# Seven block products for the second FFN's input product: a two-layer hybrid backbone on one core

## The chip, the cores and the metric

One core of one Trainium2 chip runs the whole kernel in one launch. The metric is device time in microseconds (us), lower is better: the median of the runs shown. The profile is of one further execution. Engines: TensorE (PE; its weight loads are listed as PEld), VectorE (DVE), ScalarE (ACT), GpSimd (POOL) and SyncE (SP), which issues most of the loads and stores.

## The reference, cut to what matters

Two layers over 512 latent and 256 context tokens of width 1024. Layer 0 mixes with gated DeltaNet and Mamba-2 SSD, layer 1 with differential attention and multi-head latent attention. Each layer ends in a SwiGLU FFN; only the latent tokens are returned, so layer 1's FFN runs on 512 tokens, layer 0's on 768.

```
D_MODEL = 1024; SEQ = 512; CTX_LEN = 256; FFN_HIDDEN = 2816
def swiglu(h, w_in, w_out):
    gate, up = jnp.split(h @ w_in, 2, axis=-1)
    return (jax.nn.silu(gate) * up) @ w_out
```

Here h is the RMS-normalised stream, scaled and shifted by the condition, w_in is 1024 x 5632 and w_out 2816 x 1024. The result, times a gate of the condition, is added to the stream. All tensors are float32.

## The kernel before, in words

**Three matmuls for one.** Each float32 operand is split into a high part (a copy rounded by the output type fp32r) and a low part (operand minus high part). A product is high x high + high x low + low x high: three matmuls per 128 x 128 block of weights, in `product` (L549, matmuls on L561 to L563). ScalarE makes the high parts of weights (`hi_slab`, L530, into `Wh`), POOL the low parts (`lo_slab`, L538, into `Wl`).

**Slabs.** Weights come from memory in slabs of up to 2048 columns, 1 MB, in two halves (`load_slab`, L507), into two buffers `raws`; `Wh` and `Wl` also have two each. A slab is loaded when the low parts of the slab two before are made. An input slab of an FFN ("fi" stages) holds the gate and the up columns of one hidden chunk of 128; an output slab ("fo" stages) holds two of the eight output chunks for the hidden chunks of a group. The 22 hidden chunks are worked off in groups: input slabs of a group, Silu and multiply into a hidden tile, output product of the group, added into the stream `xT` by `residual` (L3077).

**Layer 1's FFN before** has groups of 8, 8 and 6 chunks. PE runs `pe_wide` (L573): per slab the gate chunk and the up chunk, each 8 blocks x 3 matmuls of 512 columns. ACT applies Silu to the gate (L2103), DVE multiplies by the up part (L3256), ACT copies the high part (`Gh`, L2108), DVE subtracts the low part (`Gl`, L3259). The first slab of the first group runs in two halves of 256 tokens, because the norm of the tokens arrives in halves.

**Layer 0's FFN before** has groups of 2, 4, 4, 4, 4 and 4 chunks. The group of two runs as above. In the others each input slab is a 2 x 2 block matrix (halves of the 1024 rows; gate and up) times a 2 x 2 block matrix of tokens (halves of the 1024 rows; halves of the 768 tokens), made with seven block products instead of eight:
- `dve_tokens` and `dve_token_lows` (L3158, L3151) make four sums of token blocks once per FFN, ACT their high parts (`act_tokens`, L2060).
- `dve_sums` (L3181; L3190 to L3199) makes four sums of a slab's weight blocks, each 128 x 512; one is written over a block of `raws`.
- `act_piece` (L2045) and `pool_piece` (L2522, L2529) make the high and low parts of the seven weight pieces, 128 x 512 each.
- `pe_seven` (L1465) runs products 0 to 6, each 4 blocks x 3 matmuls of 384 columns, into PSUM banks 0, 1, 2, 3, 0, 2, 3. Product 4 waits until ACT has copied bank 0 away (`st_m1`), products 5 and 6 until DVE has made its second and fourth sum from banks 2 and 3 (`st_u`).
- `dve_seven` (L3202) adds the products into gate and up, `act_seven` (L2067) does the Silus and the hidden tile's high part, and the pieces of the slab after this one.
- `pe_fo` (L672) starts the output product with the first two output chunks over all hidden chunks but the last, and only then waits for the last one's low part.

The order on each engine is written out by hand in these functions; engines wait for one another by semaphores. In `dve_seven` the first three weight sums of the next slab come ahead of the sums of this slab's products, the fourth between them:

```
                if more:
                    dve_sums(dve, x + 1, (0, 1, 2))
                if x == 0:
                    dve.wait_ge(sig("t_lo"), past("t_lo") + 8)
                dve.wait_ge(sig("st_m1"), past("st_m1") + x + 1)
                dve.wait_ge(sig("st_done"), past("st_done") + 5 * x + 2)
                nc.vector.tensor_tensor(gate_sum, first_sum, ps[:, 1, 0:HALF], ALU.add).then_inc(sig("st_u"), 1)
```

Layer 0's FFN also carries other work of DVE and ACT (`dve_late`, `act_late`: later layers' condition vectors, L2694, L2698, L2042).

Of the kernel before, what the change touches and what calls it, by code (L numbers as in the profile page):

```python
# [10 lines left out]
KD = D // P  # L11
# [103 lines left out]
def schedule():  # L115

    table, slab, use, chunk = {}, 0, 0, 0
    stages = [("in0", 26, 1), ("out0", 8, 0)]  # L120
    for layer in (0, 1):
        if layer:
            stages += [("qk1", 8, 1), ("lat1", 4, 1), ("dv1", 4, 1), ("uq1", 6, 1), ("ukv1", 8, 1), ("out1", 8, 0)]
        for g, n in enumerate(GROUPS[layer]):
# [90 lines left out]
def slabs(a):  # L215
# [18 lines left out]
    for layer in range(2):  # L234
        fi, fo = by_row(a["ffn_w_in"][layer]).reshape(P, KD, 2, HIDDEN), by_row(a["ffn_w_out"][layer])
        for g, n in enumerate(GROUPS[layer]):
            c0 = sum(GROUPS[layer][:g])
# [32 lines left out]
def build(nc, a, out, scr):  # L270
# [21 lines left out]
    with whole:  # L292
# [52 lines left out]
        with ExitStack() as st:  # L345
# [18 lines left out]
            with ExitStack() as s2:  # L364
                Gh, Gl = tile(s2, "Gh", [8, T], f32r), tile(s2, "Gl", [8, T], f32r)
                sgb = [tile(s2, f"sgb{j}", [T]) for j in range(2)]
                hdb = [tile(s2, f"hdb{j}", [T]) for j in range(2)]
# [149 lines left out]
        def width(n, i):  # L517
# [6 lines left out]
            for l in (0, 1):  # L524
                for g, m in enumerate(GROUPS[l]):
# [146 lines left out]
        def pe_fo(pe, grp, first, n):  # L672

            n0, ns, u0, c0 = S[f"fo0{grp}"]

            def chunk(k, **more):
# [3 lines left out]
                        rhs=lambda c, t0, t1: (G0h[:, c, t0:t1], G0l[:, c, t0:t1]), k=n, w=T, **more)  # L680
# [10 lines left out]
        def pe_fo_split(pe):  # L691

            n0, ns, u0, c0 = S["fo05"]
            first, n = sum(GROUPS[0][:5]), GROUPS[0][5]
# [733 lines left out]
        FIRST = S["fi01"][0]  # L1428

        def slab_of(x):  # L1430

            return S[f"fi0{x // 4 + 1}"][0] + x % 4
# [21 lines left out]
        def token_sum(b, j):  # L1454

            return late_sum if (b, j) == (1, 3) else spare[j]

        def seven_tokens(q, k):

            if q in (1, 2, 3):  # L1460
                return tuple(t[:, k, :] for t in Tb[q - 1])
            c, t0 = {0: (k, 0), 4: (4 + k, 0), 5: (k, HALF), 6: (4 + k, HALF)}[q]
            return Hh[:, c, t0:t0 + HALF], Hl[:, c, t0:t0 + HALF]

        def pe_seven(pe, grp):  # L1465

            n0, ns, u0, c0 = S[f"fi0{grp}"]
            for s in range(ns):
                x = 4 * (grp - 1) + s
                for q, bank in enumerate(SEVEN):  # L1470
                    if q < 6:
                        pe.wait_ge(sig("st_lo"), past("st_lo") + (6 * x + (q if s else HI_ORDER.index(q)) + 1))
# [10 lines left out]
                    if x == 0 and q in (1, 2, 3, 5):  # L1483
                        pe.wait_ge(sig("t_lo"), past("t_lo") + (8 if q == 5 else 6))
                    h, l, o = piece(Wh, q), piece(Wl, q), ps[:, bank, 0:HALF]
                    for k in range(4):
                        at = slice(P * k, P * k + P)
                        th, tl = seven_tokens(q, k)
# [5 lines left out]
        def pe_ffn(pe, layer, w):  # L1494
            hh, hl = (H1h, H1l) if layer else (Hh, Hl)
            gh, gl = (Gh, Gl) if layer else (G0h, G0l)
# [563 lines left out]
        def act_tokens(act, b, js):  # L2060

            for j in js:
                dst = Hh[:, 2 * b:2 * b + 2, HALF:T] if j == 3 else Tb[j][0][:, 2 * b:2 * b + 2, :]
                act.wait_ge(sig("t_b"), past("t_b") + 8 * b + (6, 3, 5, 8)[j])
                nc.scalar.activation(dst, token_sum(b, j), ACT.Copy).then_inc(sig("t_hi"), 1)

        def act_seven(act, grp):  # L2067

            n0, ns, u0, c0 = S[f"fi0{grp}"]
            for s in range(ns):  # L2070
                x = 4 * (grp - 1) + s
                act_late(act, f"fi0{grp}", s // 2, s % 2)
                act.wait_ge(sig("st_done"), past("st_done") + 5 * x + 1)
                nc.scalar.activation(first_sum, ps[:, 0, 0:HALF], ACT.Copy).then_inc(sig("st_m1"), 1)
# [7 lines left out]
                nc.scalar.activation(sg[:, 0:HALF], first_sum, ACT.Silu).then_inc(sig("st_sl"), 1)  # L2082
# [4 lines left out]
                nc.scalar.activation(sg[:, HALF:T], gate_sum, ACT.Silu).then_inc(sig("st_sl"), 1)  # L2087
# [3 lines left out]
                nc.scalar.activation(G0h[:, s, :], hd[:, :], ACT.Copy).then_inc(sig("hid_hi"), 1)  # L2091

        def act_ffn(act, layer, w):
            gh = Gh if layer else G0h
            for grp, n in enumerate(GROUPS[layer]):
                name = f"fi{layer}{grp}"

                def hidden(i, jj, u0):
                    gate, prod = (sgb[jj], hdb[jj]) if layer else (sg, hd)
# [3 lines left out]
                    nc.scalar.activation(in_halves(gate[:, :]) if by_halves else gate[:, 0:w], halved(0) if by_halves else pairbank(0, w),  # L2103
                                         ACT.Silu).then_inc(sig("gemm_evac0"), 1)
                    if not layer:
                        act_tokens(act, jj, (1, 2, 0))
                    act.wait_ge(sig("gemm_evac1"), 2 * i + u0 + jj + 2)
                    nc.scalar.activation(gh[:, ds(2 * i + jj, 1), 0:w], prod[:, 0:w].unsqueeze(1), ACT.Copy)\  # L2108
# [13 lines left out]
                if layer or not grp:  # L2122
                    act_stage(act, name, hidden, begun=(grp == 0))
                else:
                    act_seven(act, grp)
                if (layer, grp) == (0, 5):
                    act_fo_split(act)
                elif layer:
                    act_stage(act, f"fo{layer}{grp}", None, prefetch=grp < 2)
                else:  # L2130
                    def evac(i, jj, u0):
                        if type(i) is int and (i, jj) == (1, 1):
                            for q in (0, 1, 4):
# [398 lines left out]
        def pool_ffn0(pool):  # L2532
            lo_slab(pool, S["fi00"][0] + 1, 0)
            fo = S["fo00"][0]
# [17 lines left out]
        def gpsimd_program(pool):  # L2552
# [29 lines left out]
            pool_ffn0(pool)  # L2582
# [568 lines left out]
        def dve_token_lows(dve, b, js):  # L3151

            for j in js:
                h, l = (t[:, 2 * b:2 * b + 2, HALF:T] for t in (Hh, Hl)) if j == 3 else (t[:, 2 * b:2 * b + 2, :] for t in Tb[j])
                dve.wait_ge(sig("t_hi"), past("t_hi") + 1 + (6 + b if j == 3 else 3 * b + (1, 2, 0).index(j)))
                nc.vector.tensor_tensor(l, token_sum(b, j), h.bitcast(f32), ALU.subtract).then_inc(sig("t_lo"), 1)

        def dve_tokens(dve, b, steps):  # L3158

            def half(c, t0):  # L3160
                return tuple(t[:, c + 2 * b:c + 2 * b + 2, t0:t0 + HALF].bitcast(f32) for t in (Hh, Hl))

            def step(n, after, o, x, y, op, free=None):
                if n not in steps:
                    return
                if after:
                    dve.wait_ge(sig("t_b"), past("t_b") + 8 * b + after)
                if b and free:
                    dve.wait_ge(sig("t_lo"), past("t_lo") + free)
                nc.vector.tensor_tensor(o, x, y, op).then_inc(sig("t_b"), 1)  # L3170
            t = [token_sum(b, j) for j in range(4)]
            step(1, 0, t[1], *half(4, HALF), ALU.add, 1)
            step(2, 0, t[2], *half(0, HALF), ALU.add, 2)
# [7 lines left out]
        def dve_sums(dve, x, js):  # L3181
# [20 lines left out]
        def dve_seven(dve, grp):  # L3202

            n0, ns, u0, c0 = S[f"fi0{grp}"]
            for s in range(ns):
                x = 4 * (grp - 1) + s
# [577 lines left out]
```

## Time and profile before

| what | us |
|---|---|
| median of 3 runs (2739.97 to 2747.77) | 2743.35 |
| the profiled execution | 2744.71 |
| its span, first to last instruction | 2742.9 |
| PE busy in the span | 2550.6 |
| DVE, ACT, POOL busy | 1601.6, 1133.3, 954.9 |

The span is the time between the first and the last instruction that the profile has. Times in the trace are counted from the span's start. A matmul's listed duration includes its way through the array, so consecutive matmuls overlap: what a matmul costs is the distance of two starts. Layer 0's FFN lies at about 1120 to 1610 us, layer 1's at 2369 to 2740.

### The profile page before, as it was taken

To read this page: it belongs to the slowest core of one execution; us is meant where nothing else is said; L and a number is where in the kernel's file an instruction comes from. 1 tells how busy PE (TensorE), PEld (TensorE's weight loads), DVE (VectorE), ACT (ScalarE), POOL (GpSimd) and SP (SyncE) were. 2 spreads that over 40 slices of the span, in tenths; PEclk is the share of its full clock that TensorE was granted. 3 is DMA by queue.
4 is the path that set the end of the run, shared out by engine and by line. 5 is a ranking of instruction groups with operands and counts; after the bars stand their busy time and mean duration, and the time that the engine had idled before them with its cause. 6 is when DMAs were issued, how large, how long until landed. Compare 5 with 4: busy or idle time off the path is not lost.

```text
span 2742.9 us, 41491 instructions
## 1 busy us (share of the span) xinstructions
PE 2550.6 (93%) x15622; PEld 2262.8 (82%) x15622; DVE 1601.6 (58%) x2540; ACT 1133.3 (41%) x2028; POOL 954.9 (35%) x515
## 2 busy tenths in 40 slices
PE   7999999868689999899999999999889999899999
PEld 5999999766575688899999987989678877788887
DVE  4988885466767841877767769632666653411111
ACT  4444432435457531433233335433666664322221
POOL 2222223444536522265455533222200012344443
PEclk9999999979799999999999999999999999999999
DMA  7344455203010031123343423323674312132222
GB/s 278 121 136 130 133 177 201 81 25 127 25 61 33 28 135 62 56 91 131 123 138 131 142 97 108 128 96 116 232 237 131 126 31 72 64 107 93 92 98 86
DMA packets 125278, 307.12 MB, mean 112 GB/s; under 512 B 11840, under 2 KB 40000, under 8 KB 123712
## 3 DMA queue, kind: packets, MB, share of 16 engines
q1 hardware_dynamic: 103088, 258.32, 27.8%
q10 hardware_dynamic: 22032, 46.67, 4.9%
q8 instruction: 103, 1.69, 0.3%
q14 instruction: 55, 0.45, 0.1%
HBM read 249.10 MB, written 55.84 MB: 111 GB/s over the span
## 4 chain that ended last, share of the span: by engine, by line
PE 65%; DVE 13%; issue 12%; ACT 6%; POOL 2%; ACTq 1%; DMA 1%; DVEq 0%; SPq 0%; POOLq 0%
PE ps L561 12%; PE ps L562 12%; PE ps L563 12%; DVE ybuf L2761 4%; PE ps L1489 3%; PE ps L1490 3%; PE ps L1491 3%; PE ps L1390 2%; PE ps L1366 2%; PE ps L1376 2%; ACT prb L2148 2%; POOL Wl L542 1%; DVE ps L2834 1%; DVE Vall L2838 1%; PE ps L1090 1%
## 5 line engine op out<-in xcount | busy, mean ns | idle before, releaser
L542 POOL TENSOR_TENSOR Wl<-raws,Wh 128x2048 fp32r<-128x2048 f32 (+3 forms) x129 | 504.2, 3909 | 1380.0 <-ACT Wh L536 1371.1
L561 PE MATMUL ps<-Hh,Wh 128*128 128x384 f32 (+2 forms) x1152 | 402.0, 349 | 20.8 <-ACT ubuf L1684 11.5
L562 PE MATMUL ps<-Hl,Wh 128*128 128x384 f32 (+2 forms) x1152 | 392.7, 341 | 0.0
L563 PE MATMUL ps<-Hh,Wl 128*128 128x384 f32 (+2 forms) x1152 | 392.6, 341 | 0.0
L536 ACT ACTIVATE Wh<-raws 128x2048 fp32r<-128x2048 f32 (+3 forms) x131 | 209.5, 1600 | 192.9 <-PE ps L563 138.8
L561 PEld LDWEIGHTS ps<-Hh,Wh 128*128 128x128 f32 x1152 | 218.0, 189 | 34.7 <-ACT ubuf L1684 14.0
L3084 DVE SCALAR_TENSOR_TENSOR xT<-ps,mod,xT 128x384 f32<-128x384 f32 (+3 forms) x174 | 84.4, 532 | 276.3 <-PE ps L563 276.3
L562 PEld LDWEIGHTS ps<-Hl,Wh 128*128 128x128 f32 x1152 | 218.0, 189 | 7.0 <-issue 2.6
L563 PEld LDWEIGHTS ps<-Hh,Wl 128*128 128x128 f32 x1152 | 218.0, 189 | 4.8
L2761 DVE SCALAR_TENSOR_TENSOR ybuf<-ubuf,vec,ybuf 128x770 f32<-128x770 f32 x144 | 188.5, 1309 | 42.9 <-ACT ybuf L1690 28.1
L561 PE MATMUL ps<-H1h,Wh 128*128 128x512 f32 (+1 forms) x368 | 141.7, 385 | 4.5 <-DVE H1l L2643 3.4
L2529 POOL TENSOR_TENSOR Wl<-raws,Wh 128x512 fp32r<-128x512 f32 x80 | 116.5, 1467 | 70.6 <-ACT Wh L2058 70.6
L562 PE MATMUL ps<-H1l,Wh 128*128 128x512 f32 (+1 forms) x368 | 140.3, 381 | 0.0
L563 PE MATMUL ps<-H1h,Wl 128*128 128x512 f32 (+1 forms) x368 | 140.3, 381 | 0.0
L561 PE MATMUL ps<-G0h,Wh 128*128 128x384 f32 (+2 forms) x352 | 119.0, 338 | 5.9 <-DVE xT L3084 3.0
L3256 DVE TENSOR_TENSOR hdb<-sgb,ps 128x512 f32<-128x512 f32 x22 | 15.1, 687 | 187.2 <-PE ps L563 187.2
L562 PE MATMUL ps<-G0l,Wh 128*128 128x384 f32 (+2 forms) x352 | 117.8, 335 | 0.0
L563 PE MATMUL ps<-G0h,Wl 128*128 128x384 f32 (+2 forms) x352 | 117.8, 335 | 0.0
L1489 PE MATMUL ps<-Hh,Wh 128*128 128x384 f32 x320 | 107.2, 335 | 1.7 <-issue 1.2
L2673 DVE SCALAR_TENSOR_TENSOR ps<-ada,sil 128x1024 f32<-128x1024 f32 x64 | 95.4, 1509 | 20.9 <-DMA ada<-in_ada 20.0
L1491 PE MATMUL ps<-Hh,Wl 128*128 128x384 f32 x320 | 106.9, 334 | 0.0
L1490 PE MATMUL ps<-Hl,Wh 128*128 128x384 f32 x320 | 106.9, 334 | 0.0
(462 smaller groups left out, 6577.1 us busy)
## 6 DMA issues: line engine op xcount, KB each, us to landing
raws<-in_slabs SPq DMA_DIRECT2D x218, 512.0 KB, 4.6
adl<-in_ada ACTq DMA_DIRECT2D x48, 512.0 KB, 3.6
ada<-in_ada SPq DMA_DIRECT2D x32, 512.0 KB, 4.4
raws<-in_slabs SPq DMA_DIRECT2D x54, 256.0 KB, 3.0
chunks<-obuf ACTq DMA_DIRECT2D x52, 256.0 KB, 3.4
ada<-in_ada SPq DMA_DIRECT2D x8, 1024.0 KB, 4.9
chunks<-obuf ACTq DMA_DIRECT2D x52, 128.0 KB, 3.6
chunks<-uh SPq DMA_DIRECT2D x17, 384.0 KB, 2.3
```

Of the source, the lines that this page charges most:

```text
L536: nc.scalar.activation(Wh[n % 2][:, 0:w], raw[n % 2][:, 0:w], ACT.Copy).then_inc(sig("slab_hi"), 1)
L542: nc.gpsimd.tensor_tensor(Wl[n % 2][:, 0:w], raw[n % 2][:, 0:w], Wh[n % 2][:, 0:w].bitcast(f32), ALU.subtract).then_inc(sig("slab_lo"), 1)
L561: nc.tensor.matmul(o, lhs(c)[0], rhs(c, t0, t1)[0], start=(s == 0), stop=False)
L562: nc.tensor.matmul(o, lhs(c)[0], rhs(c, t0, t1)[1], start=False, stop=False)
L563: last = nc.tensor.matmul(o, lhs(c)[1], rhs(c, t0, t1)[0], start=False, stop=(s == k - 1))
L1489: nc.tensor.matmul(o, h[:, at], th, start=(k == 0), stop=False)
L1490: nc.tensor.matmul(o, h[:, at], tl, start=False, stop=False)
L1491: ins = nc.tensor.matmul(o, l[:, at], th, start=False, stop=(k == 3))
L2529: nc.gpsimd.tensor_tensor(by_k(piece(Wl, q)), source(n, q), by_k(piece(Wh, q)).bitcast(f32), ALU.subtract)\
L2673: nc.vector.scalar_tensor_tensor(banks(4 + 2 * x, 2, D), ada[j][:, 0:D], 1.0, sil[:, x, :], ALU.mult, ALU.mult, accum_out=macc[:, x, j:j + ...
L2761: nc.vector.scalar_tensor_tensor(ybuf[cc][:, 0:770], ubuf[cc][:, k:k + 770], w, ybuf[cc][:, 0:770], ALU.mult, ALU.add).then_inc(sig("conv_ ...
L3084: ins = nc.vector.scalar_tensor_tensor(x, ps[:, 2 * pair + b, at:at + t1 - t0], mod[:, ds(k + c, 1)], x, ALU.mult, ALU.add)
```

## The change

Layer 1's FFN gets layer 0's form: groups of 2, 4, 4, 4, 4 and 4 chunks, and in all but the first group the input product as seven block products of 4 x 3 matmuls, of 256 columns (half of 512 tokens) instead of layer 0's 384. The functions of the seven products take the layer as a parameter; layer 0's calls are as before. The hidden tiles `Gh`, `Gl`, `sgb`, `hdb` of layer 1 go, and layer 0's `G0h`, `G0l`, `sg`, `hd` serve both. The output product runs as `pe_fo` in layer 1 too. ACT's loops over slabs of the other stages stay.

```diff
-GROUPS = ((2, 4, 4, 4, 4, 4), (8, 8, 6))
+GROUPS = (2, 4, 4, 4, 4, 4)
...
+        def width_of(layer):
+
+            return LAT // 2 if layer else HALF
+
+        def normed_of(layer):
+
+            return (H1h, H1l) if layer else (Hh, Hl)
...
-        def pe_seven(pe, grp):
-
-            n0, ns, u0, c0 = S[f"fi0{grp}"]
+        def pe_seven(pe, layer, grp):
+
+            n0, ns, u0, c0 = S[f"fi{layer}{grp}"]
             for s in range(ns):
-                x = 4 * (grp - 1) + s
+                x = 20 * layer + 4 * (grp - 1) + s
...
-                    h, l, o = piece(Wh, q), piece(Wl, q), ps[:, bank, 0:HALF]
+                    h, l, o = piece(Wh, q), piece(Wl, q), ps[:, bank, 0:width_of(layer)]
...
-            for grp, n in enumerate(GROUPS[layer]):
-                if layer or not grp:
-                    pe_wide(pe, f"fi{layer}{grp}", KD, hh, hl, w, r=None if grp else 2 * layer + 1)
+            for grp, n in enumerate(GROUPS):
+                if grp:
+                    pe_seven(pe, layer, grp)
                 else:
-                    pe_seven(pe, grp)
-                first = 22 * layer + sum(GROUPS[layer][:grp])
+                    pe_wide(pe, f"fi{layer}0", KD, *normed_of(layer), w, r=2 * layer + 1)
                 if (layer, grp) == (0, 5):
                     pe_fo_split(pe)
-                elif not layer:
-                    pe_fo(pe, grp, first, n)
                 else:
-                    pe_wide(pe, f"fo{layer}{grp}", n, gh, gl, w, ready=lambda s: pe.wait_ge(sig("hid_lo"), first + s + 1))
+                    pe_fo(pe, layer, grp, 22 * layer + sum(GROUPS[:grp]), n)
...
                     if layer:
-                        return
-                    if jj == 0:
+                        pass
+                    elif jj == 0:
...
-                        act.wait_ge(sig("gemm_done"), S["fo00"][3])
+                    if jj:
+                        act.wait_ge(sig("gemm_done"), S[f"fo{layer}0"][3])
                         for b in range(2):
-                            act_tokens(act, b, (3,))
...
+                            act_tokens(act, layer, b, (3,))
...
-            for grp in range(3):
-                pool_stage(pool, f"fi1{grp}")
-                pool_stage(pool, f"fo1{grp}", prefetch=(grp < 2))
+            pool_ffn(pool, 1)
...
                 for k in range(KD):
-                    residual(dve, c0 + k + 1, k % 2, 0, 5, k, w)
+                    residual(dve, c0 + k + 1, k % 2, layer, 5, k, w)
+                    if grp == 5:
+                        continue
                     if grp:
-                        dve_sums(dve, 4 * grp, range(4) if k == 4 else ())
+                        dve_sums(dve, 20 * layer + 4 * grp, range(4) if k == 4 else ())
```

## Rows read from the trace of the kernel before

**Rows 1.** The page: busy time by engine, and the chain of waits by engine.

```profile
PE 2550.6 (93%) x15622; PEld 2262.8 (82%) x15622; DVE 1601.6 (58%) x2540; ACT 1133.3 (41%) x2028; POOL 954.9 (35%) x515
...
PE 65%; DVE 13%; issue 12%; ACT 6%; POOL 2%; ACTq 1%; DMA 1%; DVEq 0%; SPq 0%; POOLq 0%
```

**Rows 2.** Windows: stretch, length, busy per engine, granted clock, DMA share, GB/s.

```profile
2391.00:2740.00 349.00, 348.52 (x1539) 288.37 (x1538) 47.85 (x68) 83.70 (x75) 143.17 (x32) 1.00 0.28 93
...
2383.00:2387.00 4.00, 3.84 (x16) 3.37 (x15) 4.00 (x11) 2.59 (x6) 0.00 (x0) 0.57 0.62 205
...
1150.00:1156.00 6.00, 3.23 (x17) 2.92 (x18) 5.96 (x11) 4.01 (x6) 2.17 (x2) 1.00 0.00 0
...
1468.00:1483.00 15.00, 15.00 (x88) 15.00 (x87) 12.63 (x20) 6.30 (x12) 10.04 (x7) 1.00 0.43 145
```

**Rows 3.** Timeline of PE, layer 1's FFN: start, duration, what, [idle before].

```profile
2375.07 0.28 PE L561 MATMUL ps<-H1h,Wh 128*128 128x256 f32 x1
...
2378.90 0.28 PE L563 MATMUL ps<-H1h,Wl 128*128 128x256 f32 x1
2382.41 0.39 PE L561 MATMUL ps<-H1h,Wh 128*128 128x256 f32 x1 [3.23 <-DVE H1l L2643]
...
2391.17 0.40 PE L561 MATMUL ps<-H1h,Wh 128*128 128x512 f32 x1
...
2467.36 0.39 PE L561 MATMUL ps<-Gh,Wh 128*128 128x512 f32 x1
```

**Rows 4.** Timeline of PE, layer 0's FFN: first output product, a later group's start.

```profile
1147.46 0.33 PE L561 MATMUL ps<-G0h,Wh 128*128 128x384 f32 x1
...
1155.15 0.44 PE L561 MATMUL ps<-G0h,Wh 128*128 128x384 f32 x1 [2.23 <-POOL Wl L542]
...
1168.92 0.33 PE L1489 MATMUL ps<-Hh,Wh 128*128 128x384 f32 x1
...
1449.75 0.33 PE L1489 MATMUL ps<-Hh,Wh 128*128 128x384 f32 x1
...
1450.79 0.34 PE L1489 MATMUL ps<-Hh,Wh 128*128 128x384 f32 x1
```

**Rows 5.** Timeline of DVE, layer 0's FFN: weight sums.

```profile
1176.98 1.69 DVE L3190 TENSOR_TENSOR sum<-raws 128x512 f32<-128x512 f32 x1 [3.73 <-POOL Wl L2529]
...
1453.20 0.68 DVE L3190 TENSOR_TENSOR sum<-raws 128x512 f32<-128x512 f32 x1
1453.92 1.77 DVE L3193 TENSOR_TENSOR sum<-sum,raws 128x512 f32<-128x512 f32 x1
...
1457.33 0.95 DVE L3199 TENSOR_TENSOR gone<-raws,sum 128x512 f32<-128x512 f32 x1
```

**Rows 6.** Timeline of POOL, same stretch: low parts of weight pieces.

```profile
1451.98 1.28 POOL L2529 TENSOR_TENSOR Wl<-gone,Wh 128x512 fp32r<-128x512 f32 x1
1453.85 1.29 POOL L2529 TENSOR_TENSOR Wl<-raws,Wh 128x512 fp32r<-128x512 f32 x1 [0.59 <-ACT Wh L2058]
1456.44 1.30 POOL L2529 TENSOR_TENSOR Wl<-sum,Wh 128x512 fp32r<-128x512 f32 x1 [1.29 <-ACT Wh L2058]
1457.69 1.75 POOL L2529 TENSOR_TENSOR Wl<-raws,Wh 128x512 fp32r<-128x512 f32 x1
```

**Rows 7.** Groups by line and form, 1160 to 1610 us: count | busy us, mean ns | idle.

```profile
L3234 DVE TENSOR_TENSOR gone<-gone,ps 128x384 f32<-128x384 f32 x20 | 11.0, 552 | 9.2 <-PE ps L1491 9.2
...
L536 ACT ACTIVATE Wh<-raws 128x1024 fp32r<-128x1024 f32 x18 | 19.0, 1057 | 76.1 <-PE ps L563 51.1 <-PE ps L1491 25.0
...
L2087 ACT ACTIVATE sg<-gone 128x384 f32<-128x384 f32 x20 | 10.5, 526 | 17.3 <-DVE gone L3234 16.9
...
L542 POOL TENSOR_TENSOR Wl<-raws,Wh 128x1024 fp32r<-128x1024 f32 x18 | 43.3, 2404 | 93.9 <-ACT Wh L536 93.9
```

**Rows 8.** Groups by line and form, 2391 to 2743 us.

```profile
L3256 DVE TENSOR_TENSOR hdb<-sgb,ps 128x512 f32<-128x512 f32 x22 | 15.1, 687 | 187.2 <-PE ps L563 187.2
...
L2108 ACT ACTIVATE Gh<-hdb 128x512 f32 x14 | 8.9, 633 | 79.5 <-DVE hdb L3256 79.5
```

More of the change, by code:

```diff
@@ L123, in schedule @@
             stages += [("qk1", 8, 1), ("lat1", 4, 1), ("dv1", 4, 1), ("uq1", 6, 1), ("ukv1", 8, 1), ("out1", 8, 0)]
-        for g, n in enumerate(GROUPS[layer]):
+        for g, n in enumerate(GROUPS):
             stages += [(f"fi{layer}{g}", n, 1), (f"fo{layer}{g}", 4, 1)]
@@ L235, in slabs @@
         fi, fo = by_row(a["ffn_w_in"][layer]).reshape(P, KD, 2, HIDDEN), by_row(a["ffn_w_out"][layer])
-        for g, n in enumerate(GROUPS[layer]):
-            c0 = sum(GROUPS[layer][:g])
+        for g, n in enumerate(GROUPS):
+            c0 = sum(GROUPS[:g])
             for s in range(n):
@@ L364, in build @@
             with ExitStack() as s2:
-                Gh, Gl = tile(s2, "Gh", [8, T], f32r), tile(s2, "Gl", [8, T], f32r)
-                sgb = [tile(s2, f"sgb{j}", [T]) for j in range(2)]
-                hdb = [tile(s2, f"hdb{j}", [T]) for j in range(2)]
+                tile(s2, "inner", [1024])
             with ExitStack() as s2:
@@ L524, in width @@
             for l in (0, 1):
-                for g, m in enumerate(GROUPS[l]):
+                for g, m in enumerate(GROUPS):
                     if S[f"fo{l}{g}"][0] <= n < S[f"fo{l}{g}"][0] + 4:
@@ L670, in first_mixed, with pe_fo @@
                     done="gemm_done" if s1 == 16 else None, span=(s0, s1))
-        def pe_fo(pe, grp, first, n):
-            n0, ns, u0, c0 = S[f"fo0{grp}"]
+        def pe_fo(pe, layer, grp, first, n):
+            n0, ns, u0, c0 = S[f"fo{layer}{grp}"]
             def chunk(k, **more):
@@ L693, in pe_fo_split @@
             n0, ns, u0, c0 = S["fo05"]
-            first, n = sum(GROUPS[0][:5]), GROUPS[0][5]
+            first, n = sum(GROUPS[:5]), GROUPS[5]
             def chunk(k, j, **more):
@@ L3166, in step @@
                 if after:
-                    dve.wait_ge(sig("t_b"), past("t_b") + 8 * b + after)
+                    dve.wait_ge(sig("t_b"), past("t_b") + 16 * layer + 8 * b + after)
                 if b and free:
-                    dve.wait_ge(sig("t_lo"), past("t_lo") + free)
+                    dve.wait_ge(sig("t_lo"), past("t_lo") + 8 * layer + free)
                 nc.vector.tensor_tensor(o, x, y, op).then_inc(sig("t_b"), 1)
-            t = [token_sum(b, j) for j in range(4)]
-            step(1, 0, t[1], *half(4, HALF), ALU.add, 1)
-            step(2, 0, t[2], *half(0, HALF), ALU.add, 2)
+            t = [token_sum(layer, b, j) for j in range(4)]
+            step(1, 0, t[1], *half(4, w), ALU.add, 1)
+            step(2, 0, t[2], *half(0, w), ALU.add, 2)
             step(3, 2, t[1], t[1], t[2], ALU.subtract)
@@ L3240, in dve_ffn @@
+                dve.wait_ge(sig("hid_hi"), 2 + 2 * layer + x + 1)
+                nc.vector.tensor_tensor(G0l[:, s, 0:2 * w], hd[:, 0:2 * w], G0h[:, s, 0:2 * w].bitcast(f32), ALU.subtract).then_inc(sig("hid_lo"), 1)
         def dve_ffn(dve, layer, w):
-            gh, gl = (Gh, Gl) if layer else (G0h, G0l)
-            for grp, n in enumerate(GROUPS[layer]):
-                first = 22 * layer + sum(GROUPS[layer][:grp])
+            for grp, n in enumerate(GROUPS):
+                first = 22 * layer + sum(GROUPS[:grp])
@@ L3247, in hidden @@
                     for jj in range(2):
-                        gate, prod = (sgb[jj], hdb[jj]) if layer else (sg, hd)
-                        if not layer:
-                            dve_tokens(dve, jj, range(1, 9) if jj == 0 else range(1, 7))
+                        dve_tokens(dve, layer, jj, range(1, 9) if jj == 0 else range(1, 7))
                         dve.wait_ge(sig("gemm_done"), 4 * i + c0 + 2 * jj + 2)
@@ L3276, in dve_ffn @@
                 n0, ns, u0, c0 = S[f"fo{layer}{grp}"]
[L3277 to L3282 removed]
                 for k in range(KD):
[L3284 removed]
+                    residual(dve, c0 + k + 1, k % 2, layer, 5, k, w)
+                    if grp == 5:
+                        continue
                     if grp:
[L3286 removed]
+                        dve_sums(dve, 20 * layer + 4 * grp, range(4) if k == 4 else ())
                     else:
                         for b, j in {1: ((1, 1), (1, 2)), 3: ((1, 0), (0, 3)), 4: ((1, 3),)}.get(k, ()):
[L3289 to L3290 removed]
+                            dve_token_lows(dve, layer, b, (j,))
+                        dve_sums(dve, 20 * layer, {5: (0,), 6: (1,), 7: (2, 3)}.get(k, ()))
                     if k % 2:
[L3292 removed]
+                        dve_late(dve, f"fo{layer}{grp}", k // 4, k // 2 % 2)
         def dve_qkv1(dve):
@@ L3506, in sp_ffn @@
         def sp_ffn(sp, layer):
-            for grp in range(len(GROUPS[layer])):
+            for grp in range(len(GROUPS)):
                 sp_stage(sp, f"fi{layer}{grp}")
```

193 lines of the change are left out of this document (91 added, 102 removed).

## The prediction

> **What bounds the kernel now.** I read the page's busy table and chain of waits first [rows 1]: TensorE (PE) is busy 93% of the span and leads the chain with 65%. Those are means over all stages, so I then asked for the stretch that the change rewrites, the second FFN from its second slab on (the first of [rows 2]): in 349 us PE is busy 348.5, VectorE (DVE) 48, ScalarE 84, GpSimd (POOL) 143. That stage is pure PE time, with the other engines far from full. So whatever leaves PE there is gained, and whatever makes PE wait is lost at once.
>
> **The change, part by part.** The profiled execution took 2744.7 us (span 2742.9 and 1.8 around it), 1.4 above the median of the runs shown; I take the difference against it and add it to the median, 2743.35.
>
> *1. Fewer columns on PE.* 20 of the 22 input slabs go from 48 matmuls of 512 columns to 84 of 256 (7 products x 4 chunks x 3). Starts at 512 columns: 2467.36 - 2391.17 = 76.19 us for seven slabs [rows 3], 10.88 a slab, 227 ns each. At 256 columns, with a fresh weight load each: 2378.90 - 2375.07 = 3.83 us for 32, 119.7 ns each, not half of 227. 84 x 0.1197 = 10.05. Saved: 0.83 x 20 = **16.5 us**. The output product has the same matmuls (22 x 8 x 3 of 512 columns) in six groups instead of three: nothing.
> By the Trainium skill (TensorE: Matmul & The Clock Gate, "Wait — 56ns, not 53.3ns?") a warm matmul costs its columns at 2.4 GHz plus about 2.5 ns; by that this term would be 48 x 0.216 - 84 x 0.109 = 1.2 us a slab, an estimate of 23 us in all. The rows show some 13 ns above the columns in both sizes, and the measurement decides.
>
> *2. Work that has to fit under a shorter slab.* Each of these slabs brings POOL 7 subtractions of 512 columns for the low weight parts where it had one of 2048; DVE 4 weight sums (three slabs of four do those of the next slab; the first slab's are made in the output product before), 9 adds and multiplies of 256 columns and one low part; ScalarE 7 copies. The first FFN runs just this, 384 wide, so its rows price it. There PE needs 84 x 0.1733 = 14.56 us a slab ((1450.79 - 1449.75)/6 [rows 4]); here it needs 10.05, and the 512-column weight work doesn't shrink.
>
> The row that decides is how POOL and DVE get on [rows 5, 6]. The DVE sum of 1453.92 takes 1.77 us where its neighbour takes 0.68: a POOL subtraction ran from 1453.85 to 1455.14, and the sum ended 0.55 after that. The sum of 1457.33 ended 1458.28, 0.54 after the subtraction of 1456.44 ended; the next subtraction, issued 1457.69, took 1.75 and ended 1459.44, 1.16 after the sum. So a POOL subtraction and a DVE operation with both inputs in SBUF never run together: each waits for the other's end, 1.16 us of POOL, 0.55 of DVE at 512 columns. DVE adds that read PSUM are free of it (L3234: 552 ns mean over 20 [rows 7]).
> The Trainium skill (SBUF — State Buffer, "SBUF: two separate sides") says the same as a rule: GpSimd and a DVE operation with two SBUF inputs hold one port pair for a whole instruction, and the loser stops. The trace agrees (1.77 against 0.68). If they only slowed each other the turn below would go and the sum would be that of rival B.
>
> One turn of that port, per slab that prepares the next: 7 x 1.16 + 5 x 0.55 (four sums, one low part) + 2 x about 0.3 (multiplies with both inputs in SBUF, half the columns: an estimate) = 11.5. Walking the issue orders through one slab I find the port free for about 0.3 more, where a subtraction waits for ScalarE's copy: **11.8 us against PE's 10.05**. In the first FFN the same turn (some 12.2 with wider multiplies) fits into 14.56, so it hides there.
>
> Why PE must follow: products 5 and 6 reuse PSUM banks 2 and 3 and wait for DVE's second and fourth sum of partial products, and DVE gets to these only after the last slab's low part and the next slab's sums, each of which may sit behind a 1.16 us subtraction. Behind the waiting DVE operation stand the adds that empty banks, ScalarE's copies of pieces 1 to 3 and its Silu, and so POOL again.
>
> A group of four: the subtraction of piece 6 of slab 0 starts 1451.98 - 1449.75 = 2.23 us after the group [rows 4, 6]; it can't be earlier, since pieces 5 and 6 wait for the output product's last chunk. Three turns later, at 2.23 + 3 x 11.8 = 37.6, that of slab 3 starts. Slab 2's last product ended about 3.4 before that: to be seen 0.25, DVE add 0.42 (from 552 ns at 384 and 687 at 512 columns), Silu 0.45 (526 at 384), multiply 0.4 and ScalarE's copy 0.63, low part 0.55 [rows 5, 7, 8], and 0.7 behind POOL. So slab 3 starts at 34.2, prepares nothing, runs in 10.05 and ends at 44.25; PE alone would end at 40.2. That is 4.05 x 5 groups = **+20.2 us**. Bounds: if POOL always fell into DVE's free time, 0; if each of the fourteen holds of a turn cost 0.1 of hand-over more (13.2), 8.3 x 5 = 41. I take the turn by the rows.
>
> *3. The first small group.* Two slabs as before, then an output product of 2 chunks, while DVE makes the token sums (8 + 8 additions, 8 low parts). The first FFN's twin: from 1147.46 to 1168.92 = 21.46 us [rows 4] for 96 matmuls of 384 columns, 16.64: 4.8 of waiting, the longest 2.23 for POOL, because ScalarE converts the second output slab only after the token copies that wait for DVE. All those DVE lengths shrink to two thirds, but so does PE's cover. I take **+4.8**, bounds 3 and 7. After it the weight sums of slab 0 are late: in the twin DVE's first sum of slab 1 waits until 1176.98 [rows 5], 8.06 after the product's start, against 2.23 in a later group: 5.8 late. There PE had slack and lost some 2.7; here none is left, and by the same walk POOL's seven pieces come 6.3 late: **+6.3**, bounds 2.7 and 8.
>
> *4. Into the output product.* The second output slab is converted only when the last hidden chunk is: add, Silu, multiply, copy (2.2), convert 1.06, subtract 2.40 [rows 7]: 5.7 after the last product, where PE has 24 x 0.227 = 5.44 of work. +0.25 x 5 = **+1.2**, bounds 0 and 3. The low part of the last chunk (2.9) lies under the 4.1 us of the first 18 matmuls. Slab loads have some 5 us to spare. The end (last residual and store) stays.
>
> Sum: -16.5 + 20.2 + 4.8 + 6.3 + 1.2 = +16.0: **2759.4**; the likeliest case's own range is 2752 to 2770.
>
> **Rivals.**
> A. *The cover half holds.* POOL's pieces have up to 5 us until PE wants them, so they may slide into DVE's waits: half of the 20.2, and small ends of the others (4, 4, 0.5): +2.1, 2745.5. For it: a group has only three turns. Against: the port's sum, not its order, exceeds the slab.
> B. *PE stays the bound.* Only the small group costs: -16.5 + 4.8 + 2.7 + 0 = -9.0, 2734.3; with its lower end 2732. For it: the first FFN keeps PE busy for 15.00 of the 15 us from 1468 to 1483, with POOL at 10.0 and DVE at 12.6 [rows 2]. Against: there a slab has 4.5 us more.
> C. *The stalls also bring the clock down.* After 3.23 us without work at 2382.41 [rows 3] the granted clock was 0.57 in 2383 to 2387 [rows 2], half speed (1.2 GHz) for most of it; its 16 matmuls were busy 3.84 us instead of 16 x 0.12 = 1.9: 1.9 lost. If each of 12 waits (two a group, two in the small one) did that: +23, 2782. It decides if single waits get as long as 3 us. Against: at the wait of 2.23 us in 1150 to 1156 the clock stood at 1.00 [rows 2], and I expect 1.4 to 1.8 inside a group; only one wait of group 1 nears 3.3.
> D. That it doesn't do what it says: seven for eight products is fixed in the code, so PE's 10.05 holds at full clock; no chance of its own.
>
> **How the numbers follow.** Forecast 0.62, A 0.15, B 0.15, C 0.08. What can be told from no change is 0.3%, 8.2 us: 2735.1 to 2751.6. The forecast is slower in all but 0.02, A mostly no change (0.12, the rest slower), B 0.10 faster and 0.05 no change, C slower; 0.02 of the forecast I leave to a faster outcome by a cost misjudged. So faster 0.12, same 0.17, slower 0.71. For 8 in 10 the range has to take in A and the nearer ends of B and C: 2736 to 2774.
>
> **What would show it.** After: matmuls of 256 columns 120 ns apart within a product; inside the groups PE idle before product 5 and, less, product 6 for DVE's sums, in slabs 1 and 2, none in slab 3; slabs 1 and 2 about 11.8 us, slab 3 10.05; DVE's weight sums often 1.2 to 1.8 long, POOL busy through. Fewer than 2 us of PE waits in a group of four would prove me wrong in part 2; no wait above 1 us behind the small group, in part 3; a granted clock under 1 in the groups would be C.

## The result and the profile after

The changed kernel takes **2768.43 us** (median of 6 runs, 2762.19 to 2769.96), the kernel before on the same chip 2741.71 (6 runs, 2739.49 to 2747.77): ratio 1.0089, 95% interval 1.0074 to 1.0105. It is slower by 0.9%, on the side that was forecast (2759.4, range 2736 to 2774) and inside the likeliest case's own 2752 to 2770. The change by itself is larger than forecast: +26.7 us between the medians and +24.5 between the profiled executions, where +16.0 was worked out. The profiled execution took 2769.22 us, span 2767.4. One run of a variant below (e1) took 4145.94 us at a granted clock of 0.557 and is left out of medians and ratios.

The page's busy and chain lines, against [rows 1]:

```profile
PE 2552.0 (92%) x16342; PEld 2291.9 (83%) x16342; DVE 1804.3 (65%) x2828; ACT 1192.0 (43%) x2208; POOL 1068.3 (39%) x647
...
PE 58%; DVE 16%; issue 14%; ACT 7%; POOL 4%; DMA 1%; ACTq 1%; DVEq 0%; SPq 0%; POOLq 0%
```

The page alone would mislead: PE is as busy as before. What was saved in columns came back as waiting: PE's share of the chain fell from 65% to 58%, and DVE, POOL, ScalarE and issue took it over. The windows, against [rows 2] (length, busy per engine, granted clock): a stretch of large groups, then two stretches behind long waits.

```profile
2460.00:2740.00 280.00, 266.77 (x1825) 245.52 (x1825) 186.16 (x270) 111.55 (x201) 211.33 (x135) 1.00 0.28 93
...
2411.00:2415.00 4.00, 4.00 (x11) 3.12 (x11) 1.05 (x2) 0.00 (x0) 1.45 (x1) 0.57 0.53 160
2436.00:2440.00 4.00, 4.00 (x24) 4.00 (x25) 2.95 (x6) 1.57 (x3) 4.00 (x4) 0.66 0.14 53
```

PE now idles 13.2 of 280 us where it idled 0.5 of 349; POOL is at 75% (was 41%), DVE at 66% (was 14%). PE's waits from the first output product to the end, by what released them (total, times, longest):

```profile
PE ps L1503 <- DVE gone L3227: 12.3, 14, 1.2
PE ps L1503 <- issue: 2.9, 1, 2.9
PE ps L559 <- POOL Wl L540: 2.7, 1, 2.7
PE ps L559 <- DVE xT L3092: 2.4, 6, 1.1
PE ps L1503 <- POOL Wl L2537: 2.4, 2, 1.2
PE ps L559 <- DVE G0l L3266: 0.4, 1, 0.4
```

The first line is product 5 of slabs 0, 1 and 2 of the five groups, behind DVE's second sum of partial products (L3227). The fifteenth such wait, slab 0 of group 1, is the second line: the same sum ended at 2435.64 there, 0.1 before PE went on. PE's timeline, against [rows 3]: the small output product (2404.11) with its longest wait and half speed behind it, group 1 (2422.58) with another such wait, then group 2 whole, from 2495.41 to the output product at 2540.02.

```profile
2404.11 0.39 PE L559 MATMUL ps<-G0h,Wh 128*128 128x512 f32 x1
...
2410.81 0.50 PE L559 MATMUL ps<-G0h,Wh 128*128 128x512 f32 x1 [2.71 <-POOL Wl L540]
...
2412.16 0.63 PE L560 MATMUL ps<-G0l,Wh 128*128 128x512 f32 x1
2412.58 0.63 PE L561 MATMUL ps<-G0h,Wl 128*128 128x512 f32 x1
...
2422.58 0.28 PE L1503 MATMUL ps<-H1h,Wh 128*128 128x256 f32 x1
...
2435.74 0.55 PE L1503 MATMUL ps<-H1h,Wh 128*128 128x256 f32 x1 [2.91 <-issue]
...
2495.41 0.28 PE L1503 MATMUL ps<-H1h,Wh 128*128 128x256 f32 x1
...
2503.04 0.36 PE L1503 MATMUL ps<-H1h,Wh 128*128 128x256 f32 x1 [0.28 <-DVE gone L3227]
...
2514.86 0.36 PE L1503 MATMUL ps<-H1h,Wh 128*128 128x256 f32 x1 [1.18 <-DVE gone L3227]
...
2526.67 0.35 PE L1503 MATMUL ps<-H1h,Wh 128*128 128x256 f32 x1 [1.17 <-DVE gone L3227]
...
2540.02 0.40 PE L559 MATMUL ps<-G0h,Wh 128*128 128x512 f32 x1
```

From product 5 of one slab to that of the next is 11.82 and 11.81 us, the turn that was worked out as 11.8; a group takes 44.61 where PE alone needs 40.2. DVE and POOL of a turn of group 1, against [rows 5, 6]:

```profile
2454.66 1.78 DVE L3199 TENSOR_TENSOR sum<-raws 128x512 f32<-128x512 f32 x1
2456.47 1.67 DVE L3202 TENSOR_TENSOR sum<-sum,raws 128x512 f32<-128x512 f32 x1
2458.07 0.68 DVE L3204 TENSOR_TENSOR raws<-raws 128x512 f32<-128x512 f32 x1
```

```profile
2454.16 1.73 POOL L2537 TENSOR_TENSOR Wl<-gone,Wh 128x512 fp32r<-128x512 f32 x1
2455.85 1.74 POOL L2537 TENSOR_TENSOR Wl<-raws,Wh 128x512 fp32r<-128x512 f32 x1
2458.88 1.28 POOL L2537 TENSOR_TENSOR Wl<-sum,Wh 128x512 fp32r<-128x512 f32 x1 [1.29 <-ACT Wh L2067]
```

A sum of the same form takes 0.68 us where POOL is idle (2458.07) and 1.67 to 1.78 beside it, and POOL's subtraction 1.28 or 1.74. Read the ends: POOL's first ended 2455.89 and the sum 2456.44, 0.55 later; POOL's second ended 2457.59 and the next sum 2458.14, again 0.55. Laid over one another, POOL's subtractions and the DVE operations with two SBUF inputs cover 11.68 us of the 11.82 from 2503.04 to 2514.86, so that pair as a whole is full, though neither engine is.

### The profile page after: what moved, and what is told of

The parts are those of the page before. It is cut to its first block, busy times and chain, and to the rows that moved or that the text cites. A ratio compares the mean times of both kernels' runs of the same rounds, so it can differ in the third digit from the quotient of the medians.

```text
span 2767.4 us, 43644 instructions
## 1 busy us (share of the span) xinstructions
PE 2552.0 (92%) x16342; PEld 2291.9 (83%) x16342; DVE 1804.3 (65%) x2828; ACT 1192.0 (43%) x2208; POOL 1068.3 (39%) x647
## 4 chain that ended last, share of the span: by engine, by line
PE 58%; DVE 16%; issue 14%; ACT 7%; POOL 4%; DMA 1%; ACTq 1%; DVEq 0%; SPq 0%; POOLq 0%
PE ps L559 9%; PE ps L560 8%; PE ps L561 8%; PE ps L1503 5%; PE ps L1505 4%; PE ps L1504 4%; DVE ybuf L2769 4%; PE ps L1388 2%; PE ps L1364 2%; POOL Wl L540 2%; PE ps L1374 2%; ACT prb L2156 2%; DVE ps L2842 1%; POOL Wl L2537 1%; DVE Vall L2846 1%
## 5 line engine op out<-in xcount | busy, mean ns | idle before, releaser
L540 POOL TENSOR_TENSOR Wl<-raws,Wh 128x2048 fp32r<-128x2048 f32 (+2 forms) x121 | 414.4, 3426 | 1262.4 <-ACT Wh L534 1253.5
L2537 POOL TENSOR_TENSOR Wl<-raws,Wh 128x512 fp32r<-128x512 f32 x160 | 238.6, 1501 | 72.2 <-ACT Wh L2067 72.2
L3092 DVE SCALAR_TENSOR_TENSOR xT<-ps,mod,xT 128x512 f32<-128x512 f32 (+3 forms) x198 | 102.0, 560 | 239.9 <-PE ps L561 239.9
L534 ACT ACTIVATE Wh<-raws 128x2048 fp32r<-128x2048 f32 (+2 forms) x123 | 173.7, 1414 | 169.8 <-PE ps L561 101.1
L1503 PE MATMUL ps<-Th,Wh 128*128 128x384 f32 (+1 forms) x480 | 148.8, 310 | 3.4 <-POOL Wl L2537 3.4
L1505 PE MATMUL ps<-Th,Wl 128*128 128x384 f32 (+1 forms) x480 | 148.4, 309 | 0.0
L1504 PE MATMUL ps<-Tl,Wh 128*128 128x384 f32 (+1 forms) x480 | 148.4, 309 | 0.0
L2537 POOL TENSOR_TENSOR Wl<-sum,Wh 128x512 fp32r<-128x512 f32 x80 | 106.7, 1333 | 66.4 <-ACT Wh L2067 66.4
L559 PEld LDWEIGHTS ps<-G0h,Wh 128*128 128x128 f32 x528 | 99.6, 189 | 27.0 <-POOL Wl L540 9.5
L2067 ACT ACTIVATE Wh<-raws 128x512 fp32r<-128x512 f32 x160 | 96.2, 622 | 55.2 <-PE ps L561 40.8
```

What stands on the lines that cost most here:

```text
L534: nc.scalar.activation(Wh[n % 2][:, 0:w], raw[n % 2][:, 0:w], ACT.Copy).then_inc(sig("slab_hi"), 1)
L540: nc.gpsimd.tensor_tensor(Wl[n % 2][:, 0:w], raw[n % 2][:, 0:w], Wh[n % 2][:, 0:w].bitcast(f32), ALU.subtract).then_inc(sig("slab_lo"), 1)
L559: nc.tensor.matmul(o, lhs(c)[0], rhs(c, t0, t1)[0], start=(s == 0), stop=False)
L1503: nc.tensor.matmul(o, h[:, at], th, start=(k == 0), stop=False)
L1504: nc.tensor.matmul(o, h[:, at], tl, start=False, stop=False)
L1505: ins = nc.tensor.matmul(o, l[:, at], th, start=False, stop=(k == 3))
```

## The experiments

The first table is read from PE's timeline of each run's profiled execution, in us: the small output product, the first block group, the mean of groups 2 to 5, and PE's way from the first output product to its last matmul. The last column is what the study decides by, since all that lies ahead of it varies from execution to execution (see the end); each of its numbers is of one execution. For the kernel before, the way is taken from 2402.05, which is 2391.17 + 10.88 [rows 3], to its last matmul at 2739.13.

| kernel | small output | group 1 | groups 2-5 | way | whole (median) |
|---|---|---|---|---|---|
| before | - | - | - | 337.1 | 2741.7 to 2743.7 |
| after | 18.47 | 50.52 | 44.64 | 359.3 | 2768.43 |
| e1_sums_from_psum | 19.18 | 43.56 | 40.31 | 335.4 | 2743.41 |
| e2_hd_in_psum | 18.54 | 48.80 | 42.99 | 351.2 | 2757.54 |
| d1_one_more_two_sbuf | 17.83 | 52.60 | 46.91 | 371.9 | 2784.16 |
| d2_one_more_one_psum | 17.10 | 50.32 | 44.66 | 359.3 | 2766.20 |
| e3_convert_early | 15.49 | 51.36 | 44.64 | 357.1 | 2766.28 |
| e4_groups_only | 18.32 | 45.38 | 43.70 | 356.1 | 2763.73 |
| e5_groups_and_order | 18.41 | 45.35 | 43.69 | 356.2 | 2765.31 |
| e6_port_free | 15.49 | 45.16 | 40.31 | 333.7 | 2739.46 |
| e7_port_free_early | 14.86 | 44.33 | 40.31 | 332.2 | 2738.57 |
| e8_tokens_later | 15.70 | 44.34 | 40.31 | 333.1 | 2743.09 |

**The port: four runs.** The theory is part 2 of the prediction, the rival that VectorE simply has too much in its chain.

```
# e1, in each of the four sums of layer 1 (shortened), as in:
-   tensor_tensor(by_k(weight_sums[3]), a21, a22, ALU.add)
+   tensor_tensor(by_k(weight_sums[3]), by_k(ps[:, 4, :]), a22, ALU.add)
# e2, dve_seven and act_seven, layer 1:  hd[...]  becomes  ps[:, 5, ...]
# d1, ahead of the first sum (d2: by_k(ps[:, 5, :]) in place of a21):
+   tensor_tensor(by_k(ps[:, 5, :]), a21, a22, ALU.add)
```

> In layer 1 one of the two SBUF inputs of each of the four weight sums is read from an unused PSUM bank instead (the values of these sums are therefore not the kernel's own); number, length, order and waits of all instructions stay. Port theory: the 11.8 us turn of slabs 1 and 2 is POOL's seven lows (8.15 us) plus the VectorE operations with two SBUF inputs that hold them up; without the sums the turn is 9.3 us, under the 10.05 us of TensorE, so groups 2 to 5 take 40.2 to 41 us instead of 44.6 and the whole 2748 us (2742 to 2753). Rival, VectorE's own chain of sums, adds and multiplies is what is long: unchanged, 2768 us (2764 to 2772).

Measured 2743.41 (ratio to before 0.9998, 0.9989 to 1.0007), groups 40.31: PE's pace. The same operations in the same order, and the loss in groups 2 to 5 is gone. Group 1 gets 7.0 us shorter too: its wait of 2.91 is down to 0.93. The groups by line and form from 2460 to 2740 us, first of the changed kernel, then of e1 (count | busy us, mean ns | idle):

```profile
L2537 POOL TENSOR_TENSOR Wl<-raws,Wh 128x512 fp32r<-128x512 f32 x67 | 102.8, 1544 | 1.5 <-ACT Wh L2067 1.5
L2537 POOL TENSOR_TENSOR Wl<-sum,Wh 128x512 fp32r<-128x512 f32 x34 | 45.1, 1327 | 21.9 <-ACT Wh L2067 21.9
...
L3202 DVE TENSOR_TENSOR sum<-sum,raws 128x512 f32<-128x512 f32 x16 | 27.0, 1687 | 0.6
```

```profile
L2537 POOL TENSOR_TENSOR Wl<-raws,Wh 128x512 fp32r<-128x512 f32 x64 | 85.9, 1353 | 8.9 <-ACT Wh L2067 8.9
...
L2537 POOL TENSOR_TENSOR Wl<-sum,Wh 128x512 fp32r<-128x512 f32 x32 | 41.5, 1296 | 9.2 <-ACT Wh L2067 9.1
...
L3203 DVE TENSOR_TENSOR sum<-sum,ps 128x512 f32<-128x512 f32 x16 | 11.0, 687 | 0.5
```

With one input from PSUM the sum takes 687 ns instead of 1687. POOL's subtraction on blocks of `raws` is 0.19 us shorter on the mean. POOL's waits for ScalarE change place: ahead of these subtractions they grow from 1.5 to 8.9 us, ahead of those on the sums, where the changed kernel pauses once a turn for 1.29, they fall from 21.9 to 9.2. With less on both engines, their two kinds of operation cover 9.15 us of a slab of 10.05.

> In layer 1's seven-product groups the gated product hd lies in an unused PSUM bank instead of SBUF, so that its two multiplies and the low part of the hidden values have one SBUF input each; the sums are left as they are. Port theory: 1.15 us less hold per slab, turn 10.65 us, a group 42.3 us, 2757 us (2752 to 2761). Rival, only the sums matter, since nothing of POOL stands beside the multiplies: 2768 us (2764 to 2772). Rival, VectorE's chain: 2768 us, or slower where PSUM makes these operations longer.

Measured 2757.54 (1.0054, 1.0041 to 1.0067), where the port theory had 2757. That nearness is in part luck, as groups 2 to 5 take 42.99 and not 42.3, and PE's way is only 8.2 us shorter. The turn, read from product 5 to product 5, is 11.0 us:

```profile
2500.71 0.36 PE L1503 MATMUL ps<-H1h,Wh 128*128 128x256 f32 x1 [0.26 <-DVE gone L3229]
...
2511.71 0.36 PE L1503 MATMUL ps<-H1h,Wh 128*128 128x256 f32 x1 [0.36 <-DVE gone L3229]
```

So without the holds of three short operations a turn is 0.8 us shorter, not the 1.15 expected; group 1 gained 1.7, the other groups 1.65 each.

> The changed kernel with one more VectorE operation per slab of layer 1, ahead of the first weight sum: 128x512, both inputs in SBUF, its result (unused) into a free PSUM bank. Port theory (the turn of slabs 1 and 2 is POOL's lows plus the holds by VectorE operations with two SBUF inputs): about 0.6 us more per turn, and slab 3 nearer to its bound, a group 45.8 to 47 us instead of 44.6, the whole 2776 us (2772 to 2783). Rival (VectorE's chain is the bound): the same 0.6 us, 2776 us; the two part at the next run.

> The same additional operation with one of its two inputs read from the free PSUM bank, so of the same length on VectorE but without two SBUF inputs. Port theory: no hold, group 44.6 us as in the changed kernel, 2768 us (2765 to 2771). Rival (VectorE's chain is the bound): as with two SBUF inputs, 2776 us.

Measured 2784.16 (1.0152, 1.0138 to 1.0166), a little above its range, with groups of 46.91; and 2766.20 (1.0093, 1.0078 to 1.0109). This is the cleanest pair: one more operation of the same size at the same place. The waits for product 5 in group 2, d1 and then d2:

```profile
2500.22 0.36 PE L1503 MATMUL ps<-H1h,Wh 128*128 128x256 f32 x1 [1.05 <-DVE gone L3229]
...
2512.76 0.38 PE L1503 MATMUL ps<-H1h,Wh 128*128 128x256 f32 x1 [1.89 <-DVE gone L3229]
```

```profile
2495.93 0.36 PE L1503 MATMUL ps<-H1h,Wh 128*128 128x256 f32 x1 [0.35 <-DVE gone L3229]
...
2507.75 0.36 PE L1503 MATMUL ps<-H1h,Wh 128*128 128x256 f32 x1 [1.17 <-DVE gone L3229]
```

With two SBUF inputs the turn grows to 12.54 us (+0.72); with one it stays at 11.82, though DVE has 0.69 us more to do. The rival falls. The Trainium skill (SBUF — State Buffer, "SBUF: two separate sides") counts a DVE operation against GpSimd when it has two SBUF inputs; the pair agrees, 46.9 us a group against 44.7.

**The small group.**

```
# e3, act_ffn, behind the wait for the last input product (act_stage then skips its own):
+   if layer: hi_slab(act, S["fo10"][0] + 1, 0)
    for b in range(2):
        act_tokens(act, layer, b, (3,))
```

> ScalarE converts the second output slab of layer 1's small group ahead of the last token sums instead of behind them, nothing else. Theory (the 2.7 us wait at the small group's output product is this conversion coming late, and the half clock behind it a consequence): both go, small output product 18.5 to about 14.5 us, 2764 us (2761 to 2767). Rival: the token parts become late by the same amount and the wait moves to the first slab of group 1: 2768 us.

Measured 2766.28 (1.0086, 1.0073 to 1.0099), in the first range but nearer to the rival than its 2764. PE's waits in the small output product:

```profile
2404.50 0.50 PE L559 MATMUL ps<-G0h,Wh 128*128 128x512 f32 x1 [0.43 <-DVE G0l L3268]
2407.69 0.47 PE L559 MATMUL ps<-G0h,Wh 128*128 128x512 f32 x1 [1.53 <-DVE xT L3094]
2411.31 0.47 PE L559 MATMUL ps<-G0h,Wh 128*128 128x512 f32 x1 [0.64 <-DVE xT L3094]
2414.74 0.47 PE L559 MATMUL ps<-G0h,Wh 128*128 128x512 f32 x1 [0.42 <-DVE xT L3094]
```

The 2.7 us wait and the half clock behind it are gone (18.47 to 15.49), but DVE's residuals, until then hidden behind it, are late next (1.53 for the first), and group 1 gave 0.84 back.

**The grouping by itself.** e4 is the kernel before with `GROUPS` of layer 1 set to (2, 4, 4, 4, 4, 4); e5 has `pe_fo` in layer 1 besides.

> The kernel before with layer 1 in groups of 2 and five times 4 chunks, and no block products: input product of four full 10.88 us slabs each. Theory (the grouping by itself is cheap): 2744 us, 0 to 6 above the kernel before. Rival (the grouping itself, not the block products, costs the 24 us: small first group, and more turns between input and output product): 2755 us or more.

Measured 2763.73 (1.0078, 1.0065 to 1.0092): a miss, the rival was right. In parts, over PE's own need: small output product 7.4, group 1 1.9, four of the five large output products 2.1 each and the last 0.7. I put the 2.1 down to the older order and tried it.

> The kernel before in groups of 2 and five times 4 chunks, without block products, and now with the changed kernel's order in layer 1's output products (last chunk of products 0 and 1 behind the rest of both) instead of the older one, which in the run of the groups alone took 23.87 us per output product of 4 chunks against 22.3 in the changed kernel. Theory (the surprise of that run, 20 us instead of 0 to 6, is 7.4 us of small group, 1.9 of the first slab behind it, and 2.1 per output product): five times 1.5 us come off, 2756 us (2752 to 2760), and what is left above the kernel before, some 12 us, is what the grouping costs in the changed kernel too. Rival (the output product is slow in small groups whatever its order): 2763 us.

Measured 2765.31 (1.0074, 1.0060 to 1.0088), the first four large output products 23.87 as before: the second miss. The timeline of e5 shows PE's waits at the starts of the first two large input products, and between them one inside an output product:

```profile
2421.52 0.80 PE L561 MATMUL ps<-H1h,Wh 128*128 128x512 f32 x1 [5.48 <-POOL Wl L542]
...
2472.88 0.47 PE L561 MATMUL ps<-Gh,Wh 128*128 128x512 f32 x1 [0.41 <-DVE xT L3083]
...
2490.74 0.50 PE L561 MATMUL ps<-H1h,Wh 128*128 128x512 f32 x1 [1.29 <-POOL Wl L542]
```

The wait that costs stands at the end of the output product, not at its start: the next input slab's 2048-column subtraction isn't done when a small output product is over. (Behind the small one the slab itself is late too: ScalarE's conversion waits 3.75 us for its load.) The block products don't have this wait, since their first piece is 512 columns; they have others in its place. So small groups with full slabs cost 19 us of PE's way (356.1 against 337.1), and what block products give and take must not be added to that as if it were the same 19.

**Both mends in kernels that compute everything.**

```
# e6 = e2 + e3, and ScalarE, act_seven, layer 1, ahead of slab x+1's pieces:
+   for b, q in ((4, 2), (6, 0)):      # blocks a21, a11
+       activation(by_k(ps[:, b, :]), quarter(slab_of(x + 1), q), ACT.Copy)
#   three sums of slabs 1 to 3 then read a21 or a11 from there
# e7 = e6, and for the first slab of layer 1's first block group DVE's two
#   additions ahead of the next slab's sums; one token low per residual
# e8 = e7, and dve_tokens(dve, layer, 1, (7, 8)) behind the first residual
```

> The changed kernel with hd of layer 1's seven-product groups in a PSUM bank, the conversion in the small group ahead of the last token sums, and two copies by ScalarE of weight blocks into PSUM for slabs 1 to 3 of each group, from which three of the four weight sums read one input; all of the computation is there. Port theory: holds of 0.6 us per turn are left, turn under 10.05 us, groups 2 to 5 at 40.3 us, group 1 at 44, small output product 15.5: 2741 us (2737 to 2746), no difference from the kernel before that can be measured. Rival (ScalarE's two copies, 1.2 us per slab ahead of the conversions, make the lows late and become the bound): 2750 us or more.

Measured 2739.46 (0.9989, 0.9980 to 0.9998), groups 40.31, group 1 45.16 where 44 was expected. The two copies fit.

> The kernel of the previous run (holds taken away, conversion early), and besides, for slab 0 of layer 1's first block group, VectorE's two additions ahead of slab 1's weight sums, and in the small output product one token low per residual instead of two. Theory: product 5 of slab 0 no longer waits 2.9 us behind the sums, with about 1.8 us of half clock behind it, and residuals are 1 to 1.5 us less late: 4 to 6 us less than the previous run, 2736 us (2732 to 2742). Rival (slab 1's sums then come late by as much): as the previous run, 2741 us.

Measured 2738.57 (0.9985, 0.9976 to 0.9994). The direction is as expected, the gain 1.5 us of PE's way instead of 4 to 6: in e6 the 2.9 us wait was already down to 0.92, as slab 1's sums no longer stood behind POOL.

> The kernel with the holds taken away and the two reorderings, and besides in layer 1 the last two token sums behind the first residual of the small output product instead of ahead of it. Theory (product 2 of the small output product waits 1.9 us for the first residual, which stands behind these sums on VectorE): this wait goes, small output product 13.3 us instead of 14.9, 2737 us (2732 to 2741). Rival (the token parts made from these sums come late for product 5 instead, or the last residuals do): 2738.6 us as before.

Measured 2743.09 (0.9995, 0.9986 to 1.0004); PE's way 333.1 against 332.2. The rival: product 2 waits 0.24 us instead of 1.54, but products 3 and 6 wait for residuals and group 1's first product 0.86 for POOL. e7 has the lowest median. Its interval against the kernel before leaves out 1, at 0.15%, and of the 4.9 us less way the medians show 4.8; from e6, 0.9 us away, it can't be told by whole times.

## Why the prediction was right, term by term

Of the profiled executions: 2769.22 - 2744.71 = 24.5 us. Each term is read from the timelines. The direction, the range and the largest term are right; the sum is a third too small, as three of the four terms that slow the kernel, and the stretch ahead of it, came out higher than they were put.

| term | forecast | measured |
|---|---|---|
| 1. columns | -16.5 | -16.5 |
| 2. groups, port turn | +20.2 | +22.2 |
| 3. small output product | +4.8 | +7.6 |
| 3. group 1 beyond a later group | +6.3 | +5.9 |
| 4. large output products | +1.2 | +3.2 |
| ahead of the change's stage | 0 | +2.1 |
| sum | +16.0 | +24.5 |

*1* holds: matmuls 0.12 us apart, and e1's groups of 40.31 are 4 x 10.05 and 0.1 more. (The estimate of 23 us given beside this term comes to 24 by its own figures; nothing else uses it.)

*2* holds in mechanism and size, and is shown: the turn of 11.8 was measured as 11.82 and 11.81, and taking away or adding operations with two SBUF inputs moves it (9.3 expected and PE's pace seen; 11.0; 12.54), while one with a PSUM input doesn't. The four slabs of group 2 take 10.91, 11.82, 11.80 and 10.08. A group is 44.64 instead of 44.25: slab 3 starts at 34.5 instead of 34.2, as slab 0 loses 0.87 where the working left it some 0.55 (product 5 waits 0.28, product 6 0.12, and each restart costs some 0.2 us at its first matmuls). Of the signs named, POOL "busy through" did not show: it pauses 1.29 a turn, while DVE's sums run. The term is 22.2 = 5 x (44.64 - 40.2).

*3* is the step that was mis-sized most: 7.6 lies past its upper bound of 7. The wait for POOL came where the twin had it, 2.71 us for 2.23. What the forecast left out is the half clock behind it: at a granted clock of 0.57, nine matmuls of 512 columns took 3.6 us instead of 2.0, which is 1.6 of the 2.8 too little. DVE's late residual is no new term, as the twin's 4.8 has one in it:

```profile
1164.68 0.41 PE L561 MATMUL ps<-G0h,Wh 128*128 128x384 f32 x1 [0.94 <-DVE xT L3084]
```

Here it waits 1.15. The 1.6, the 0.5 of the wait for POOL and the 0.2 of this one leave some 0.5 unnamed. e3 takes the wait and the half clock away together, but not all of the 7.6, so the residuals count by themselves. Group 1's 5.9 is near the 6.3, but in part by luck: in it are 1.2 us of half clock behind the 2.91 us wait (13 matmuls 0.21 us apart), which the forecast did not have. The sum that PE waits for there stands behind slab 1's weight sums, the first of which waited 4.98 us for POOL; with these sums reading PSUM (e1) the wait is 0.93.

*4* is just past its upper bound of 3 and has the wrong cause. The second output slab's conversion was to be late by 0.25, and no large output product waits for POOL. The wait is PE's for the first residual (DVE xT, 0.25 us and a restart), which must be done before product 2 may write where product 0 was. The order of `pe_fo`, which puts the last chunks of products 0 and 1 right ahead of product 2, brings it: e5, with this order, waits 0.41 there in each large output product, and e4, with the older one, never waits for a residual. No run took it out of the changed kernel.

*Rivals.* A and B fall: the groups lost 22.2, where A had 10.1 and B nothing. C had clock falls behind 12 waits; they came behind two, in the small output product and in group 1, for about 3 us, and from 2460 to 2740 the granted clock was 1.00. The 2.1 ahead of the stage is no part of the change: see below.

## What to carry to other kernels

Count, per turn of a loop, all operations of POOL and of DVE with two SBUF inputs as one queue, as they were here, and compare that sum with PE's pace before shortening PE's work; busy shares (here 75% and 66%) don't show it, durations of one form that fall into two sizes do. Reading one input from PSUM takes a DVE operation out of that queue and costs it next to nothing (687 ns in e1; an undisturbed sum from SBUF took 0.68 us); getting the input there took ScalarE two more copies a slab in e6. A small group pays by what has to be prepared under it, not by its own work.

## What the runs showed of the hardware that was not expected

The clock's fall isn't settled by the wait alone. The same wait at the same place, 2.71 us in d2 and 2.70 in e1, was followed by full and by half speed; d2's and then e1's timeline:

```profile
2404.83 0.50 PE L559 MATMUL ps<-G0h,Wh 128*128 128x512 f32 x1 [2.71 <-POOL Wl L540]
2405.16 0.39 PE L560 MATMUL ps<-G0l,Wh 128*128 128x512 f32 x1
2405.39 0.40 PE L561 MATMUL ps<-G0h,Wl 128*128 128x512 f32 x1
```

```profile
2406.79 0.80 PE L559 MATMUL ps<-G0h,Wh 128*128 128x512 f32 x1 [2.70 <-POOL Wl L540]
2407.39 0.63 PE L560 MATMUL ps<-G0l,Wh 128*128 128x512 f32 x1
2407.81 0.63 PE L561 MATMUL ps<-G0h,Wl 128*128 128x512 f32 x1
```

In e1 it stayed at half for 6 us (granted clock 0.51 from 2407 to 2413); in d1 the wait of 1.89 us at 2512.76 was followed by 0.66 (2512 to 2517), one of 1.90 at 2582.66 by 1.00 (2582 to 2587). What decides between them stays open. The Trainium skill (TensorE: Matmul & The Clock Gate, "Wait — 56ns, not 53.3ns?") has a matmul at the lower level cost exactly its columns at 1.2 GHz, 427 ns at 512: there the trace agrees (0.43; 0.21 at 256), while at the upper level it shows some 13 ns above them.

Before any instruction that the experiments touch, executions already differ: the first output product begins between 2398.14 (d2) and 2408.07 us (e8) in the nine profiled executions of the changed kernel and its variants, with a granted clock of 1.00 and 0.83 from 2384 to 2404. That spread is larger than most single terms here, so the terms were read from the stage and not from whole times.
